# Loads, taps, exponentials and a scaling re-ordered in an encoder step on eight cores

**Profiler page.** One profiled execution on the slowest core, in us unless ns is written; L12 is line 12 of the kernel. 1 busy time (PEld: TensorE's weight loads), 2 busy tenths in 40 slices (PEclk: granted clock), 3 DMA queues, 4 the chain that ended last, 5 costly groups with the idle time before them and its releaser, 6 DMA issues.

```text
span 440.4 us, 7086 instructions; the slowest of 8 cores (432.3 to 440.4 us)
## 1 busy us (share of the span) xinstructions
PE 424.4 (96%) x2708; PEld 365.7 (83%) x2708; DVE 319.7 (73%) x584; ACT 225.7 (51%) x451; POOL 48.7 (11%) x82
## 2 busy tenths in 40 slices
PE   6898999999999899879999999999999999999997
PEld 6687888666666466556888899999999999999997
DVE  1997989797996987672457599888888888734430
ACT  3585766423115267786436286565556665533310
POOL 2899940000000000000000000000000000000000
PEclk9899999999999989986999999999999999999999
DMA  7987912223123200330063455555555555666630
GB/s 154 322 244 198 320 68 63 84 96 96 48 97 95 67 8 0 111 132 1 2 249 134 143 157 180 192 185 169 178 188 190 177 157 169 173 175 182 186 106 24
DMA packets 20474, 60.81 MB, mean 138 GB/s; under 512 B 3240, under 2 KB 6088, under 8 KB 20312
## 3 DMA queue, kind: packets, MB, share of 16 engines
q1 hardware_dynamic: 20440, 60.36, 44.9%
HBM read 58.42 MB, written 1.98 MB: 137 GB/s over the span
## 4 chain that ended last, share of the span: by engine, by line
PE 85%; DVE 7%; DMA 5%; ACT 1%; issue 1%; SPq 0%; DVEq 0%; ACTq 0%
PE bank L257 14%; PE bank L258 14%; PE bank L259 14%; PE bank L1483 12%; PE bank L1540 8%; PE bank L1741 7%; DMA pre_raw<-in_x_pre 3%; PE bank L1554 3%; DMA w_c<-in_w_c 2%; PE bank L1646 2%; PE bank L1613 2%; PE bank L1605 1%; PE bank L1595 1%; DVE s_t L967 1%; PE bank L1573 1%; DVE minus L1060 1%
## 5 line engine op out<-in xcount | busy, mean ns | idle before, releaser
L1483 PE MATMUL bank<-x_own,w_raw 128*128 128x320 f32 (+3 forms) x192 | 60.8, 474 | 0.0
L1540 PE MATMUL bank<-w_c,pre_raw 128*128 128x256 f32 x224 | 53.1, 391 | 5.3 <-DVE w_c L981 3.6
L259 PE MATMUL bank<-xf_hi,w_lo_more 128*128 128x264 f32 (+1 forms) x192 | 54.5, 284 | 0.0
L1483 PEld LDWEIGHTS bank<-x_own,w_raw 128*128 128x128 f32 x192 | 36.7, 195 | 20.8 <-issue 8.1
L257 PE MATMUL bank<-xf_hi,w_hi_more 128*128 128x264 f32 (+1 forms) x184 | 52.6, 286 | 0.0
L1540 PEld LDWEIGHTS bank<-w_c,pre_raw 128*128 128x128 f32 x224 | 42.3, 194 | 12.3 <-issue 6.0
L258 PE MATMUL bank<-xf_lo,w_hi_more 128*128 128x264 f32 (+1 forms) x184 | 52.2, 284 | 0.0
L257 PE MATMUL bank<-xf_hi,w_hi 128*128 128x262 f32 (+1 forms) x168 | 47.8, 284 | 1.4 <-DVE w_lo_more L975 1.4
L258 PE MATMUL bank<-xf_lo,w_hi 128*128 128x262 f32 (+1 forms) x168 | 47.7, 284 | 0.0
L259 PE MATMUL bank<-xf_hi,w_lo 128*128 128x264 f32 (+1 forms) x160 | 45.4, 284 | 0.0
L259 PEld LDWEIGHTS bank<-xf_hi,w_lo_more 128*128 128x128 f32 x192 | 36.1, 188 | 0.0
(11 more groups left out here) (286 smaller groups left out, 989.5 us busy)
## 6 DMA issues: line engine op xcount, KB each, us to landing
w_raw_more<-in_w_gu SPq DMA_DIRECT2D x24, 512.0 KB, 3.3
w_raw<-in_w_gu SPq DMA_DIRECT2D x20, 512.0 KB, 3.3
pre_raw<-in_x_pre SPq DMA_DIRECT2D x14, 512.0 KB, 11.3
w_raw<-in_w_z SPq DMA_DIRECT2D x12, 512.0 KB, 3.4
w_raw<-in_w_dn SPq DMA_DIRECT2D x8, 512.0 KB, 4.1
w_raw_more<-in_w_dn SPq DMA_DIRECT2D x8, 512.0 KB, 4.3
w_raw<-in_w_o SPq DMA_DIRECT2D x5, 512.0 KB, 3.5
x_own<-in_x_own SPq DMA_DIRECT2D x4, 480.0 KB, 16.3
```

Source lines behind the costliest of these rows:

```text
L259: return pe.matmul(out, s_lo, m_hi, start=False, stop=last)
L1483: ins = pe.matmul(b[:, 0:n], raw[raw_slot(u)][:, c], x_own[:, k, at:at + n], start=(k == 0), stop=(k == KD - 1))
L1540: pe.matmul(b[:, 0:D_CONV], pre_raw[j % PRE_RAW][:, k, :], wc[:, k, :], start=(k == 0), stop=(k == KD - 1))
```

**Starting point.**

- median of 3 runs (lowest to highest): 458.1 us (442.03 to 462.58)
- the profiled execution, its time: 442.21 us
- its slowest core (5), span: 440.4 us
- spans of all cores: 432.3 to 440.4 us
- TensorE, VectorE, ScalarE, GpSimd busy on core 5: 96%, 73%, 51%, 11%
- granted TensorE clock, mean, by core: 0.972 to 0.988
- the same from 184 to 212 us: core 5, core 6: 0.76, 1.00

**Reference program.**

```python
z = rmsnorm(x, p['norm_mix']) @ p['w_in']
za, zg, zq, zk, zv, zc = jnp.split(z, SPLITS, axis=-1)
a = za * jax.nn.sigmoid(zg)
a, conv_new = causal_dwconv(a, conv_past, p['conv_a_w'], p['conv_a_b'])      # 31 taps
o_a = jax.nn.silu(layernorm(a, p['conv_a_ln_g'], p['conv_a_ln_b']))
q = rmsnorm(zq.reshape(bsz, l, N_HEADS_Q, HEAD_DIM), p['q_norm'])
k = rmsnorm(zk.reshape(bsz, l, N_HEADS_KV, HEAD_DIM), p['k_norm'])
o_b, k_new, v_new = banded_window_attention(q, k, v, k_past, v_past, sinks, rel_bias, prompt)
o_c, re_new, im_new = s5_mixer(zc, ssm_re, ssm_im, ...)                      # complex-diagonal scan
mixed = jnp.concatenate([rmsnorm(o_a, g0), rmsnorm(o_b, g1), rmsnorm(o_c, g2)], axis=-1)
x = x + mixed @ p['w_out']
h = rmsnorm(x, p['norm_ffn'])
gate, ffn_new = causal_dwconv(h @ p['w_gate'], ffn_past, p['ffn_conv_w'], p['ffn_conv_b'])
x = x + (jax.nn.silu(gate) * (h @ p['w_up'])) @ p['w_down']
```

**Change tried.** Five things move. `w_c` is loaded and scaled in four pieces with a semaphore each, and VectorE adds the first tile's squares ahead of all four pieces. x tiles 6 and 7 are loaded ahead of the write of the relative bias, and no longer behind it. VectorE's taps 16 to 21 go ahead of the turning back of half 1, whose last subtraction goes behind the norm of the heads, and four taps stand before the first reciprocal where there were seven. ScalarE takes a step's exponentials before it copies out the result of two steps before. The last step's probabilities are scaled by one VectorE operation in place of four of ScalarE.

```diff
-    ... s_wc = ... [sem(f"w_c_in{i}") for i in range(2)]
+    ... s_wc = ... [sem(f"w_c_in{i}") for i in range(4)]
 ...
         load_pre(0)
-        for i in range(2):
-            ks = slice(i * KD // 2, (i + 1) * KD // 2)
+        for i in range(4):
+            ks = slice(i * KD // 4, (i + 1) * KD // 4)
             sp.dma_start(wc[:, ks, :], w["w_c"][:, ks, :]).then_inc(s_wc[i], 16)
 ...
-        load_pre(5)
+        for j in range(5, 8):
+            load_pre(j)
 
         sp.wait_ge(*emptied("rel", 0))
         sp.dma_start(rel_rows, rel[:].unsqueeze(1).to_broadcast([NHQ, CHUNK, NREL])).then_inc(s_relw, 16)
-        for j in range(6, 10):
+        for j in range(8, 10):
             load_pre(j)
 ...
         probs(0)
         for i in range(1, STEPS):
             exps(i)
+            if i >= 2:
+                o_out(i - 2)
             keys_out(i - 1)
-            probs(i)
-            o_out(i - 1)
+            if i < STEPS - 1:
+                probs(i)
 ...
         for t in range(2):
             group_square(hsq[t], omix[:, t, :], D_CONV)
+        o_out(STEPS - 2)
         keys_out(STEPS - 1)
 ...
-            dve.wait_ge(s_wc[i // 2], 16)
+            dve.wait_ge(s_wc[i], 16)
 ...
+        def last_probs(n):
+
+            dve.wait_ge(s_inv, n + 1)
+            p = prob[n % 3][:, :, 0:KEYS]
+            dve.tensor_tensor(p, p, inv[n % 3][:].unsqueeze(2).to_broadcast([P, 4, KEYS]), ALU.mult).then_inc(s_prob, 1)
 ...
-        def s5_turned_back(h, first=True, second=True):
+        def s5_turned_back(h, first=True, second=True, last=True):
 ...
                 dve.tensor_tensor(tt[0][:], tt[0][:], tt[1][:], ALU.add).then_inc(s_w_re, 1)
+            if last:
                 dve.tensor_tensor(tt[2][:], tt[2][:], tt[3][:], ALU.subtract).then_inc(s_w_im, 1)
 ...
-        wc_gain(0)
-        wc_gain(1)
         pre_rest(0)
-        wc_gain(2)
-        wc_gain(3)
+        for i in range(4):
+            wc_gain(i)
 ...
-        s5_turned_back(1)
+        conv(16, 22)
+        s5_turned_back(1, last=False)
         for i in range(1 + QT):
             head_normed(i)
-        conv(16, 18)
+        s5_turned_back(1, first=False, second=False)
 
         dve.wait_ge(s_bias, 1)
         biased(0)
-        conv(18, 25)
+        conv(22, 26)
         inverse_sums(0)
         biased(1)
         s5_scan(1, 0)
         inverse_sums(1)
         biased(2)
-        conv(25, CONV_W)
+        conv(26, CONV_W)
 ...
         inverse_sums(5)
+        last_probs(5)
         s5_turned_on(1, cosine=False, sine=False)
```

More of the change, by code:

```diff
@@ L442, in empty @@
         return free[BANKS[use]], 1
-    s_small, s_more, s_table, s_misc, s_wc = sem("small_in"), sem("more_in"), sem("table_in"), sem("misc_in"), [sem(f"w_c_in{i}") for i in range(2)]
+    s_small, s_more, s_table, s_misc, s_wc = sem("small_in"), sem("more_in"), sem("table_in"), sem("misc_in"), [sem(f"w_c_in{i}") for i in range(4)]
     s_x = [sem(f"x_own_in{i}") for i in range(4)]
```

**Effect.** New time over old: 1.0394, so slower.

The changed kernel took 459.74 us (median; 456.51 to 460.80) against 450.9 us before (442.03 to 462.58), and the ratio is 1.0394, 95% interval 1.0296 to 1.0491. In all five executions that were recorded two or four cores were granted less of TensorE's clock than the others, and the ratio sets the two with four such cores, at 459.8 and 460.8 us, against the two quick executions of the kernel before, at 442.03 and 443.7 us, whose two others took 458.1 and 462.58 us.

The account below looks back on a forecast made before the run. TensorE, busy 96% of the span, was taken to bound the kernel. Terms 0.8 + 1.7 + 1.5 + 0.7 = 4.7 us off the profiled 442.2 us gave 437.5 us, range 431 to 455.

Parts of the forecast that it names:

- the new handling of w_c: Start of the kernel: square sum moved into the load's wait and w_c landing in quarters, estimated to save 0.8 us.
- a blur of some microseconds: Granted clock around 184 to 212 us differs by core, said to blur the forecast sum by some microseconds.
- the tile loads: TensorE's 1.72 us wait for x tile 6, to vanish by loading it ahead of the relative bias write: 1.7 us.
- the slack of tile 10's load: Tile 10 landed 5.2 us before TensorE came to it at 53.65, so some delay was called free.
- The attention: Gains from the start of attention to the kernel's end: 1.5 us by the third score block, 0.7 us at the end.
- the taps and the subtraction: Start of attention: six taps into VectorE's idle 3.33 us, one subtraction and three taps moved off the chain: 1.5 us.
- the last scaling: End of the kernel: ScalarE's 1.50 us behind a 0.41 wait becomes one VectorE operation of 0.8: 0.7 us saved.
- The strongest way to a slower kernel: Delayed tile 10 costs TensorE some 3 us, slowest core draws longer lower clock: about 446 us; slower: 0.06.

**Why the prediction was wrong.**

**Main cause.** The kernel came out 3.9% slower (interval 2.96 to 4.91%) because in every one of its five executions both cores of one or two pairs (0 and 1, 2 and 3, and so on) fell to a lower clock (0.81 from about 15 to 174 us in the profiled one, 0.92 to 0.93 over the span in all) and ended near 452 to 459 us, while the others ended at 428 to 436 us. What brought this was one part of the change: VectorE sums the first tile's squares ahead of all four pieces of w_c, where the sum had stood between the second and the third. With that order alone put into the old kernel a pair fell in 7 of 8 executions; on the same chip, with only the loads of w_c in quarters, in 0 of 12, with the whole change but the old handling of w_c in 1 of 7, and with the old kernel itself in 1 of 18. Over all kernels run, on several chips, it was 33 of 52 with the new order and 16 of 116 with the old one. It is a matter of odds: the changed kernel run again had it in 5 of 11 executions, so that five of five the first time was in part bad luck, and two of the old kernel's first four executions took 458.1 and 462.58 us.

**The step that failed** is the 0.8 us credited to the new handling of w_c, its loads in quarters and the square sum ahead of its scaling. The prediction took the wait of 0.41 us in the middle of the first tile as pure loss, and the granted clock as a blur of some microseconds that is the same before and after. Both were wrong. Alone, the handling of w_c was worth nothing at the full clock (ratio 1.0015, 0.9996 to 1.0035). A likely reason is that TensorE then only came sooner to the load that it waits for at tile 6: with the tile loads put back in the changed kernel that wait was 2.96 us in the mean of the cores, 1.98 before. Another is that the first tile often lost more to the clock than to its break: on core 5 of the old kernel its second half took 2.83 us instead of 1.99, at a granted clock of 0.50, and on four cores of the changed kernel the tile took 5.38 us without any break, for the same reason. How much each reason counts was not measured. With the tile loads moved, where tile 6 no longer waits, the new handling added nothing either (0.9917 with it, 0.9918 without). And the new order changed how often the clock falls, which the prediction had no term for.

The range, 431 to 455 us, was said to hold the spread of the times before, but two of the three times before, 458.1 and 462.58 us, lay above it: the forecast started from the profiled execution of 442.2 us and treated the lower clock as a thing that strikes now and then.

**The tile loads** were credited with 1.7 us (tile 6's wait). Alone they gave a ratio of 0.9958 (0.9943 to 0.9974), 1.9 us. The size is right, but the account was incomplete in two ways. The break ahead of tile 6 cost more than its length, as behind it TensorE's clock was at half (1.2 GHz) for a while on several cores: in the old kernel tile 6 took 5.12 to 6.54 us on three cores, behind waits of 2.68 to 4.28 us, and 3.70 us on cores of the kernel with the tile loads alone, where it waited for nothing. And of tile 6's lead, 5.2 us on core 5 (33.18 against 38.42; 3.4 us of it were there at tile 1 already), 1.8 us went into waits at tiles 8 and 10 (1.21 and 0.62 us), whose loads still stood behind the bias write. The prediction had taken the slack of tile 10's load, 5.2 us, as likely to be enough, and had not looked at tile 8. By the Trainium skill's page "TensorE: Matmul & The Clock Gate" (Part 1, HAM oscillation), a wait of TensorE for a load can let its clock fall back to half, so that what follows starts cold; the times of tile 6 agree (5.12 to 6.54 us behind the wait, 3.70 without).

**The attention** was credited with 2.2 us: 1.5 for the taps and the subtraction, 0.7 for the last scaling. Alone its changes gave 0.9956 (0.9926 to 0.9986), 1.9 us. On core 5 the third score block came 4.34 us sooner in the changed kernel, but 2.98 us of that were there already when the last projection ahead of the scores began; the 1.36 us that are left, with some 3 us at half clock in that stretch both times, stand against the 1.5. The last scaling took 0.96 us where 0.8 was estimated, and four operations had taken 1.50; the first turn of the last step's probabilities started 1.05 us behind the end of the reciprocal instead of 1.59.

**The strongest way to a slower kernel** was put down as tile 10 missing its load and a draw of lower clock at the end, about 446 us. Tile 10 did wait, 0.62 us on core 5; that was small. The lower clock was the danger, but from about 15 to 174 us, at a cost of some 20 us, and not around 184 to 212 us, where the prediction had seen it differ.

**What was right** is, nearly, the sum at the full clock: 4.7 us of 442.2 was forecast, a ratio of 0.989; the changed kernel run again, where all eight cores had the full clock, took 437.3 us against 441.5 (0.9917, 0.9887 to 0.9948). That is the tile loads and the attention, 1.9 us each when alone, and nothing for w_c. Without the new handling of w_c the same ratio came out, 0.9918 (0.9889 to 0.9946), and a median over all executions of 438.19 us: the part that brought the harm brought no gain.

**What stays open.** The new order does two things at once: TensorE does tile 0 without a break, and VectorE scales w_c in one go beside it. In all profiles with the old order no core came from the start of tile 0 to that of tile 1 in under 4.89 us; with the new order many did in 3.66 to 3.74 us, at the full clock, among them all six cores that were seen at 0.81 (two in each of three profiles). The profiles also hint why it is a matter of odds. In four of their 44 pairs both cores did so in 3.67 us or less, and three of these four pairs fell; the fourth kept its clock (cores 6 and 7 in the profile of the new order alone), and none of the other 40 fell. On the cores of the new order that took longer, tile 0 mostly had no break, but ran partly at half clock. So a first tile that is unbroken and at the full clock on both cores of a pair goes with the lower clock here and does not settle it: no execution of the old order in which a pair fell was profiled, and which of the two things it is, and what decides in one execution, was not tried.

**What to carry to other kernels.**

A pause of TensorE that looks free to fill can go with a clock that stays up, as the break in the first tile did here: after a change near the start of dense matmuls, look at spans and granted clock of every core and count over several executions how often a pair falls, before the median is believed or blamed. Where TensorE is held by a load, as at tile 6, coming to it sooner gained nothing here; move the load, and follow the lead that this gives to the next loads, which still stand behind what it passed. Price a wait with the stretch of half clock behind it.

**What the runs showed of the hardware.**

A third level of TensorE's clock, 0.81 of full speed, beside the full and the half one (2.4 and 1.2 GHz): it came to both cores of a pair (0 and 1, 2 and 3, and so on) together, and to one or two pairs in most of the executions that had it. In the three profiles that show it, it set in between 14.5 and 15 us on all six cores and was gone by 174 us, though TensorE stayed busy to the end. It cost a core some 20 us (454.7 against 433.2 us). Executions of 475 to 499 us had a pair whose mean clock over the whole span was 0.80 to 0.89; they were not profiled, and how long the level held there is not known. The Trainium skill's page "TensorE: Matmul & The Clock Gate" (Part 1) tells of a peak-current limit that takes a whole die to 13/16, 0.8125, once a third core of it runs dense matmuls, and holds it while the load lasts. The level agrees (0.81 over 159 us); the reach and the duration do not: in the profile of the changed kernel a pair fell while the two other cores of its die kept 0.98 and more over the span, the level ended at 174 us with TensorE still busy, and it came in only 16 of 116 executions with the old order and 33 of 52 with the new one, with eight cores at work in each. The measurements decide.
